# Two causal-mask products side by side: pairing the mask products of even and odd key tiles in the attention stage

### What is the reference?

```python
c = jnp.cumsum(log_f, axis=1)
s = jnp.einsum('bqhd,bkhd->bhqk', q, k) * (HEAD_DIM ** -0.5)
s = s + c_q[..., :, None] - c_k[..., None, :]
s = jnp.where(k_pos <= q_pos, s, -inf)        # the causal mask
p = jax.nn.softmax(s, axis=-1)
out = jnp.einsum('bhqk,bkhd->bqhd', p, v)
```

### Which lines change?

The mask product leaves `scores` for a function of its own, `hide`. After the scores of an odd key tile come the mask products of the even tile before it and of the odd tile, one right behind the other. The order on TensorE was scores(even), mask(even), first pass, scores(odd), mask(odd), first pass; now it is scores(even), first pass, scores(odd), mask(even), mask(odd), first pass. The signal `sc` still comes with each mask product. No other engine's program is changed.

```diff
-                pe.matmul(bank[:, q0:q0 + KQ], c.identb[:], c.mask_kq[:], start=False, stop=True, skip_group_check=True).then_inc(sc, 1)
+
+            def hide(h, kb):
+                n, q0 = NT * h + kb, q_from(kb)
+                pe.matmul(c.bank[n % NSB][:, q0:q0 + KQ], c.identb[:], c.mask_kq[:], start=False, stop=True, skip_group_check=True).then_inc(sc, 1)
 ...
                     for kb in range(k0, k0 + RUN):
                         scores(h, kb)
+                        if kb % 2:
+                            hide(h, kb - 1)
+                            hide(h, kb)
                         if h == 0 and kb == 0:
```

### Where does the old version spend its time?

How to read it: one execution, slowest core, us unless ns; L and a number is a source line. 1 busy time by engine, 2 the same in 40 slices (tenths; PEclk the granted TensorE clock), 3 DMA queues, 4 the chain that set the end, 5 groups by cost and what they waited for, 6 DMA issues and landing times. The chain is left out here.

```text
span 1043.4 us, 14437 instructions; the slowest of 8 cores (1011.1 to 1043.4 us)
## 1 busy us (share of the span) xinstructions
PE 908.8 (87%) x5458; PEld 701.8 (67%) x5458; DVE 608.3 (58%) x1066; ACT 315.4 (30%) x617; POOL 151.2 (14%) x267
## 2 busy tenths in 40 slices
PE   6789999999999999989989990569999997855997
PEld 6578879888787987878767780236555565424684
DVE  5437747274564736356568833547887874477313
ACT  6323051141413223041433200074444444232110
POOL 1143400000000000000000004012534421034000
PEclk9878888889999998999999995569999999765787
DMA  8415324144353624337344278945676721850111
GB/s 229 139 49 144 64 84 123 52 139 76 105 122 93 123 74 118 76 107 171 124 143 93 91 37 138 222 107 123 148 173 145 152 74 36 233 177 1 41 61 60
DMA packets 112875, 116.50 MB, mean 112 GB/s; under 512 B 67884, under 2 KB 83862, under 8 KB 110616
## 3 DMA queue, kind: packets, MB, share of 16 engines
q1 hardware_dynamic: 108310, 93.49, 35.7%
q0 software_dynamic: 4352, 22.05, 9.7%
q10 hardware_dynamic: 144, 0.04, 0.0%
HBM read 82.53 MB, written 33.02 MB: 111 GB/s over the span
## 5 line engine op out<-in xcount | busy, mean ns | idle before, releaser
L1189 PE MATMUL banks<-x_hi,w_hi 128*128 128x512 f32 x488 | 201.2, 412 | 14.4 <-DVE u_stage L928 7.2
L1189 PE MATMUL banks<-x_lo,w_hi 128*128 128x512 f32 x488 | 198.8, 407 | 0.0
L1189 PE MATMUL banks<-x_hi,w_lo 128*128 128x512 f32 x488 | 198.3, 406 | 0.0
L1189 PEld LDWEIGHTS banks<-x_hi,w_hi 128*128 128x128 f32 x488 | 96.5, 198 | 38.5 <-DVE u_stage L928 7.6
L1524 ACT ACTIVATE probs<-banks,negc 128x512 f32<-128x512 f32 (+7 forms) x192 | 85.3, 481 | 97.9 <-PE banks L1568 90.5
L1189 PEld LDWEIGHTS banks<-x_hi,w_lo 128*128 128x128 f32 x488 | 96.4, 198 | 21.9
L1189 PEld LDWEIGHTS banks<-x_lo,w_hi 128*128 128x128 f32 x488 | 96.4, 197 | 20.7 <-issue 0.5
L1189 PE MATMUL banks<-w_hi,x_hi 128*128 128x390 f32 x224 | 85.5, 382 | 10.4 <-DVE x_lo L881 10.3
L1547 PE MATMUL banks<-k_one,qone 128*128 128x512 f32 x120 | 59.1, 517 | 31.3 <-DMA k_one<-negc_rows 22.3
L1566 PE MATMUL banks<-qhi,k_hi_lo 128*128 128x512 f32 (+7 forms) x192 | 68.5, 357 | 19.0 <-ACT qlo L1509 18.3
L928 DVE TENSOR_TENSOR u_stage<-banks,rstd_rows 128x512 f32<-128x512 f32 x24 | 27.7, 1154 | 93.0 <-PE banks L1189 75.6
(11 more groups left out here) (387 smaller groups left out, 1529.5 us busy)
## 6 DMA issues: line engine op xcount, KB each, us to landing
x_raw<-in_x_t SPq DMA_DIRECT2D x72, 256.0 KB, 5.0
out_v_all<-v_stage SPq DMA_DIRECT2D x32, 192.0 KB, 3.7
u_ft<-u_stage SPq DMA_DIRECT2D x24, 256.0 KB, 2.0
khi_t<-k_split SPq DMA_DIRECT2D x24, 256.0 KB, 2.2
klo_t<-k_split SPq DMA_DIRECT2D x24, 256.0 KB, 2.5
u_chunks<-u_ft SPq DMA_DIRECT2D x64, 96.0 KB, 4.2
k_hi_lo<-khi_t POOLq DMA_DIRECT2D x12, 512.0 KB, 8.0
k_hi_lo<-klo_t POOLq DMA_DIRECT2D x12, 512.0 KB, 10.4
```

The source lines that it names most:

```text
L1189: mm = pe.matmul(dst, lhsT, rhs, start=(k == 0 and ws is whi and xs is xhi), stop=(k == KD - 1 and ws is wlo))
```

### How long did it take before?

| what | value |
|---|---|
| median of three runs | 1080.89 us (1042.21 to 1086.49) |
| the profiled execution | 1045.11 us; span of its slowest core 1043.4 us |
| busy over the span | TensorE 87%, VectorE 58%, ScalarE 30%, GpSimd 14% |
| prompt attention: first and last mask product start | 669.5 us, 873.8 us |
| mask products | 192, 183 ns each at the median |
| ScalarE's waits for a mask product | 90.5 us, 73 times |

### What was predicted before the run?

TensorE was taken to set the pace, busy 33.4 of 35 us. Gains of 3 us against 7 us of waits gave +4 us, so 1085 us from the earlier median, range 1046 to 1096 us.

### What happened to the run time?

New time over old: 1.0066, so slower.

| | before | changed |
|---|---|---|
| median of 25 runs each | 1047.96 us (1040.33 to 1097.99) | 1052.46 us (1044.12 to 1106.86) |
| ratio | 1 | 1.0066, 95% interval 1.0036 to 1.0095 |
| profiled execution, slowest core | span 1043.4 us | 1056.12 us, span 1054.4 us |

The change made the kernel slower by 0.66%, some 6.9 us (3.8 to 9.9). Any kernel here has a slower state in some of its runs; the ratio leaves such runs out, and two of the three runs behind the 1080.89 us that the prediction started from were of that kind, which is why its 1085 us lies far above both medians.

A forecast was written before the change was run, and what follows sets the result against it.

The forecast's parts named there:

- the gain of a pair: TensorE, mask products: one 0.08 us gap goes, less 0.04 to 0.05 us weight load; 0.03 to 0.04 us, 96 pairs, some 3 us.
- the waits behind the second pair of a run: TensorE between runs of four key tiles: the value products there were to hide the wait for the bank altogether.
- the first head: Given no term of its own; it was among the heads before the last, with 15 waits at 0.35 us, 25 at 0.1.
- the granted clock: Given no term; TensorE was taken as busy 33.4 of 35 us at the full clock.
- the wait for a bank of the sum memory: Next odd tile's scores: TensorE stands about 0.35 us; 48 pairs exposed, 10 us, perhaps 3 only replacing waits for VectorE's maxima.
- Eight waits of 0.35 us: Last head: about 8 of the 48 exposed pairs make TensorE wait for the bank, 0.35 us each.
- the heads with a first pass beside them: Heads before the last: a first-pass product (about 0.3 us) hides most of a wait; 15 at 0.35 us, 25 at 0.1.
- The strongest way to a slower kernel: Bank waits reach nearly every second pair and stop weight loads: 0.5 us for each of 48, 24 us, 1105 us; slower 0.08.

### Why the loss came out larger than the sum

The kernel was forecast to lose 4 us (0.4%) and lost 0.66%, some 6.9 us with an interval of 3.8 to 9.9 us. The direction and the class (within 2%) were right, and so was the main mechanism. What failed is the time that the forecast started from and four terms of its sum. The starting time, 1080.89 us, was a median of three runs, and 25 runs put it at 1047.96 us; so the forecast of 1085 us stands 33 us above the measured 1052.46. The terms are the gain of a pair, the waits behind the second pair of a run, the first head, and the granted clock.

**The main cause** is the wait for a bank of the sum memory. With the mask products in pairs, the exponential of the even tile starts only behind the odd tile's scores, and with three banks the next odd tile needs the bank that it still reads. At the first such place of a head TensorE stood about 0.4 us (the weight load of the scores of tile 3 was idle for 0.62 us, until the exponential). In the last head, where no first-pass products fill the gap, the way from its first product to that of its last tile grew from 22.91 to 25.08 us. With the same pairs but five banks in turn it took 21.84 us.

**The last head came out as forecast by two errors that cancel.** Eight waits of 0.35 us less sixteen small gains, +2.2 us, stood against +2.2 us measured. But the gains were 1.4 us where 0.6 was forecast, and the waits 3.5 us where 2.8 was (3.2 us between three banks and five, and 0.3 us that the five-bank head lost to another wait): the eight waits at the fourth tile of each run of four were well sized (about 0.33 us each by the kernel with first pairs only), and some 0.9 us came on top from the second pairs. The forecast had the value products behind a second pair hide its wait altogether. In the last head they did not: with second pairs only it took 22.85 us, as good as before the change, where eight gains of 0.09 us should have shown.

**The gain of a pair was put too low.** It was taken as 0.03 to 0.04 us, with the second mask product paying 0.04 to 0.05 us for its own weight load. Measured, both mask products take 0.06 us from start to start where each took 0.04 us, load included, and a pair of wide tiles takes 0.11 us less in all. In the five-bank head 16 pairs gained 0.09 us each. That is why the heads with a first pass beside them, forecast at some 0.4 us more each, came out even (32.85 to 33.08 us before, 32.70 to 32.99 after): the gain pays for the waits. With pairs everywhere but in the last four tiles of a head they took 32.3 to 32.6 us, with pairs in those four alone 33.2 us.

**Head 0 was not looked at.** The rows were read from heads in full swing. In its first tiles TensorE runs at half the clock (1.2 of 2.4 GHz), and ScalarE still has its table to load, 1.28 us, in front of the first exponential. Ahead of the change the first mask product let it do so beside the scores of the next tile; now the scores of tile 3 waited for load and exponential, and 1.2 us were lost there. The granted clock then rose to its full level 8.8 us after the head's second tile began instead of 5.2 us, and the loss had grown to its full size by tile 8. Head 0 grew by 2.1 us (31.37 to 33.46), and was back at 31.3 us in the kernel that pairs only the third and fourth tile of each run. The Trainium skill has the same price for the load instruction, about 1283 ns (ScalarE: Activation LUTs, What ACT_TABLE_LOAD costs); the trace agrees with 1.28 us.

**The granted clock was left out.** The sum so far, +2.1 us in head 0, -0.3 us in the four middle ones and +2.2 us in the last, is +4.0 us for the median core. That is the forecast figure, and it is luck: the middle heads were forecast some 1.9 us too long and head 0 about 1.7 us too short. The metric is the slowest core. At the end of a head the products are narrow, and the late exponential adds a wait at tile 31; the turn to the next head (from its tile 27 on) grew from 4.64 to 4.87 us and its idle time from 0.47 to 0.51 us. Falls of the clock to 1.2 GHz began there at 7 of 40 turns instead of 3; one of the three and two of the seven came behind a longer wait, of 0.8 to 1.6 us, which in the changed kernel the trace puts down to a DMA and not to the pairs. One costs 1.2 to 1.8 us where it is short (a head of 34.97 us behind one of 33.20). Core 3, the slowest in the profile of the changed kernel, had two longer ones: the first, of 10 us, lay across two heads, of 35.0 and 36.5 us where its others took 33.0 to 33.2 us, and the second stretched its last head. With pairs at the end of the heads alone there were 14 falls, with all pairs but those there was none. That the pairs at the head's end bring the falls is shown by these two kernels; how much of the 6.9 us they make in the median run is only estimated, as what is left beyond 4.0 us, and the interval allows anything from nothing to 5.9 us. In the kernel without a fall, with all pairs but those at the heads' ends, nothing is left: the heads sum to +1.9 us, and the ratio of 1.0020 is 2.1 us, though its interval is wide. The Trainium skill tells of the gate that "the default state is throttled, and activity releases the throttle" (TensorE: Matmul & The Clock Gate, What's actually happening); the eight kernels, by and large with more falls where the turn has more idle time, agree with it.

**The strongest way to a slower kernel**, 0.5 us at each of 48 waits for a bank, with nothing saved, and 1105 us, did not come: a pair does save, and the eight exposed pairs of a middle head cost it 0.5 to 0.6 us in all (32.0 to 32.5 us with second pairs only, 32.7 to 33.0 us with all).

### What carries over to other kernels?

When the instruction that signals a result is moved back behind other work, count the buffers between it and its reader: here two tiles signalled together waited with three banks and did not with five. Put the pair where long work follows it anyway (in front of the value products it gained 0.6 us a middle head and cost the last one nothing), and look at the first and the last round of the loop by themselves, since a table load or a row of narrow products there has none of the slack that the middle has. And where the metric is the slowest core, a small wait among narrow products can cost more through the clock than by its own length: here 0.2 to 0.3 us at the end of a head, against 1.2 to 1.8 us for a fall.

### What was not expected of the hardware?

A second mask product of 16 columns with the same weights added 0.02 us from start to start, its bf16 weight load included, though the record of that load is about 0.1 us long; an fp32r load behind the same 16 columns cost 0.1 us (0.31 us for 480 columns, 0.23 us for 496 columns without such a load ahead). And the granted clock fell though TensorE's products covered 4.33 of the 4.97 us of the turn: none of the 14 falls of that kernel had a wait longer than 0.24 us ahead of it since tile 27, only narrow products with a few short waits between them.
